# Turning the probability blocks of a sparse-attention layer with a scaled diagonal in place of a scaled block and a transpose

## The chip, the cores and the metric

The kernel runs on one core of a Trainium2 chip. The metric is the device time of one execution in microseconds (us); the time of a kernel is the median of its runs. TensorE (PE) multiplies matrices and writes PSUM, VectorE (DVE) and ScalarE (ACT) do elementwise work, GpSimd (POOL) and SyncE (SP) mostly start transfers. PEld are TensorE's loads of the stationary operand, which overlap its products.

## The reference

One step of a two-layer decoder: a Mamba-2 layer, then a native sparse attention layer (three branches: compressed, selected, sliding window), for a prompt of 512 tokens and 8 sampled tokens against a cache of 1024. The part that matters is the attention of the prompt in the second layer, for each of 16 heads in 4 groups:

```
s_s = einsum(qg, k_sel) + tab[rel_bucket(dist_s)]
p_s = masked_softmax(s_s, ok_s)
o_s = einsum(p_s, v_sel)
...
s_w = einsum(qg, kvw[0]) + tab[rel_bucket(dist_w)]
p_w = masked_softmax(s_w, ok_w)
o_w = einsum(p_w, kvw[1])
...
mixed = einsum('btchd,bthc->bthd', o * silu(z), gate)
```

With 512 prompt tokens the selected and the window branch both see every earlier token, so each is a causal softmax over up to 512 keys. The softmax's denominator and the branch's gate are one factor for each query and head.

## The kernel before

All data are 32-bit floats in one tile called arena (in SBUF) and one called psum. The program has a block for each engine, written out by hand with semaphores; each engine works through its own list in order. The sparse layer for the prompt is a stage of four turns `turn(i)`, one for a group of four heads. Turns 0 to 2 also make the projections of the next group on TensorE (`product`, L1591, and `window_half`, L1601, both 128x260 products); the last turn has no such work and does the first pieces of the sampled tokens instead (`first_sequence`).

The second half of a turn is a loop over k of 16 steps (`for k in range(NK + 2)`). A step is two heads (e = 0, 1) of one branch and one block `a` of 128 queries out of four; it sees `n = (a + 1) * 128` keys. So the steps come in four cycles of a = 0, 1, 2, 3. For one step the work goes:

- TensorE multiplies queries and keys (L1706), 128 queries by n keys for each head.
- VectorE adds the bias, takes the row's maximum (L1970) and negates it (L1975).
- ScalarE makes the exponentials and their sum (L1831), in the buffer `s_sb`, rows = queries.
- VectorE takes the reciprocal of the sum (L1956) and multiplies the row by it and by the gate (L1958), in place, n columns wide, once for each head; it posts `n_ready`.
- TensorE turns each 128x128 block (L1737 calls `tr`, L328), a + 1 blocks for each head, 2(a + 1) for the step: 2, 4, 6 and 8 in a cycle, 80 in a turn, 320 in the stage.
- VectorE (head 0, L1949) and ScalarE (head 1, L1823) copy the turned blocks out of PSUM.
- After every fourth step TensorE multiplies them by the values (L1723), and VectorE multiplies by the SiLU gate and adds up (L1941, L1942).

In its list TensorE has, at iteration k, the scores of step k, one or two products of the next group, every fourth time L1723, and then the turning of step k - 1. VectorE has, at iteration k, the copy of step k - 2, reciprocal and scaling of step k - 1, and the maximum of step k.

`tr` passes the data as the stationary operand and a constant unit matrix `ident` as the moving one, as a transpose. The prompt's work in the first layer holds an ordinary 32-bit product of the same size, L726: four products of a 128x128 stationary operand with 128 columns.

Of the kernel before, what the change touches and what calls it, by code (L numbers as in the profile page):

```python
# [19 lines left out]
P = 128  # L20
# [131 lines left out]
class Arena:  # L152
# [5 lines left out]
    def take(self, n):  # L158
        a = self.at
        self.at += n  # L160
        assert self.at <= self.size, (self.at, self.size)
        return self.block[:, a:a + n]
# [18 lines left out]
def _build(nc, io, ctx):  # L181
# [17 lines left out]
    take = arena.take  # L199
    psum = ctx.enter_context(nc.psum_tensor("psum", [P, 8, 512], F32))  # L200
# [17 lines left out]
    ident, ones = const("ident"), const("ones")  # L218
# [108 lines left out]
    def tr(out, in_, k):  # L327
        return nc.tensor.transpose(out, in_, ident[0:k, 0:k])  # L328
# [12 lines left out]
    for lo, hi in pieces:  # L341
        jobs.append((lambda b, lo=lo, hi=hi: [nc.tensor.matmul(b[0:NH, 0:hi - lo], rel[0:33, :], cb[0:33, lo:hi],
                                                               start=True, stop=True)],
# [1028 lines left out]
    s_sb = [shared[:, j * SEQ:(j + 1) * SEQ] for j in range(4)]  # L1372
# [22 lines left out]
    den = take(32)  # L1395
    rden = take(2)

    sum_rows = mixed[:, 6:8].rearrange("p k t -> p (k t)")
    w_sums = [room.rearrange("p (k n) -> p k n", k=4) for room in (sum_rows[:, 0:512], sum_rows[:, 512:1024], take(512))]

# [42 lines left out]
    with nc.Block() as block:  # L1443
# [113 lines left out]
        def _(pe):  # L1557
# [63 lines left out]
            def turn(i, more=True, first=False):  # L1621
# [16 lines left out]
                for c in range(3):  # L1638
                    mm = tr(psum[0:NB, 5, c * P:(c + 1) * P], kvraw[:, c, SEQ:T], P)
# [4 lines left out]
                for j in range(16):  # L1644
                    for t in range(2):
                        mm = nc.tensor.matmul(psum[t * 32:t * 32 + NCP, 6, 0:P],
                                              kcs[:, t, 2 * j:2 * j + 16 * (NCP - 1) + 1:16], w1[:, t, j, :],
                                              start=(j == 0), stop=(j == 15))
# [44 lines left out]
                for k in range(NK + 2):  # L1693
                    if k < NK:
                        hp, r, a = step(k)
                        n = (a + 1) * P
                        for e in range(2):
                            u = 2 * k + e
                            lo = slice(e * 64, e * 64 + 64)
                            if u >= 3:  # L1700
                                pe.wait_ge(s_out.sem, s_out.at(i, u - 2))
                            if u == 0:
                                pe.wait_ge(ld_dup, i * 64 + 64)
                            if u == 2:
                                pe.wait_ge(oc_out.sem, oc_out.at(i, 1))
                            nc.tensor.matmul(psum[:, 2 + u % 3, 0:n], qT[lo, hp, a * P:(a + 1) * P], kd[lo, r, 0:n],  # L1706
                                             start=True, stop=True).then_inc(s_full.sem, 1)
                    if more and k in pieces:
                        for p, m in PIECES[pieces.index(k)]:
                            if p is None:  # L1710
                                window_half(i + 1, m)
                            else:
                                product(i + 1, p, m)
                    if k >= 5 and k % 4 == 1:
                        w = (k - 5) // 4
                        r = step(4 * w)[1]
                        pe.wait_ge(pt_dve.sem, pt_dve.at(i, 4 * w + 4))
                        pe.wait_ge(pt_act.sem, pt_act.at(i, 4 * w + 4))
                        if w:
                            pe.wait_ge(of_out.sem, of_out.at(i, w))  # L1720
                        for b in range(4):
                            for e in range(2):
                                mm = nc.tensor.matmul(psum[e * 64:e * 64 + 64, 7, b * P:SEQ], vtok[:, b, 1 + r, DH:P],  # L1723
                                                      p_row(e, b), start=(b == 0), stop=(b == 3))
                        mm.then_inc(pv_done.sem, 1)
                    if 1 <= k <= NK:
                        a = step(k - 1)[2]
                        for e in range(2):
                            v = 2 * (k - 1) + e
                            pe.wait_ge(n_ready.sem, n_ready.at(i, v + 1))  # L1730
                            if v == 0:
                                pe.wait_ge(oc_out.sem, oc_out.at(i, 1))
                            if k >= 2:
                                w = pt_act if e else pt_dve
                                pe.wait_ge(w.sem, w.at(i, k - 1))
                            for b in range(a + 1):
                                mm = tr(psum[:, 5 + e, b * P:(b + 1) * P], s_sb[v % 4][:, b * P:(b + 1) * P], P)  # L1737
                            mm.then_inc(pt_full.sem, 1)
                    if not more:
                        first_sequence(k)  # L1740
# [117 lines left out]
        def _(dve):  # L1858
# [27 lines left out]
            def turn(i, more=True):  # L1886
# [8 lines left out]
                s = Steps(dve, dve_nsa)  # L1895
# [40 lines left out]
                for k in range(NK + 3):  # L1936
                    if k >= 6 and k % 4 == 2:
                        w = (k - 6) // 4
                        hp, r, _a = step(4 * w)
                        dve.wait_ge(pv_done.sem, pv_done.at(i, w + 1))  # L1940
                        s.link(nc.vector.tensor_tensor(mixt, psum[:, 7, :], zs2[:, 2 * (1 + r) + hp, 0:SEQ], ALU.mult))  # L1941
                        s.link(nc.vector.tensor_tensor(row(hp), row(hp), mixt, ALU.add), of_out)  # L1942
                    if 2 <= k <= NK + 1:
                        a = step(k - 2)[2]
                        v = 2 * (k - 2)
                        dve.wait_ge(pt_full.sem, pt_full.at(i, v + 1))
                        if k >= 6 and a == 0:
                            dve.wait_ge(pv_done.sem, pv_done.at(i, (k - 2) // 4))
                        s.post(nc.vector.tensor_copy(p_block(0, a),  # L1949
                                                     psum[:, 5, 0:(a + 1) * P].rearrange("p (b q) -> p b q", q=P)), pt_dve)  # L1950
                    if 1 <= k <= NK:
                        hp, r, a = step(k - 1)
                        v = 2 * (k - 1)
                        n = (a + 1) * P
                        dve.wait_ge(p_ready.sem, p_ready.at(i, v + 2))
                        s.link(nc.vector.reciprocal(rden, den[:, v:v + 2]))  # L1956
                        for e in range(2):
                            s.post(nc.vector.tensor_scalar(s_sb[(v + e) % 4][:, 0:n], s_sb[(v + e) % 4][:, 0:n], rden[:, e:e + 1],  # L1958
                                                           gtok[:, a, bass.ds(i * 4 + 2 * hp + e, 1), 1 + r],
                                                           ALU.mult, ALU.mult), n_ready)  # L1960
                    if k < NK:
                        hp, r, a = step(k)
                        n = (a + 1) * P
                        for e in range(2):
                            u = 2 * k + e
                            if u >= 4:
                                dve.wait_ge(pt_full.sem, pt_full.at(i, u - 3))
                            dve.wait_ge(s_full.sem, s_full.at(i, u + 1))
                            dve.sem_inc(carrier, 1)
                            nc.vector.tensor_tensor_reduce(out=s_sb[u % 4][:, 0:n], in0=psum[:, 2 + u % 3, 0:n],  # L1970
                                                           in1=strip[:, 2 * hp + e, n - 1::-1], scale=1.0, scalar=-3e38,
                                                           op0=ALU.add, op1=ALU.max, accum_out=top[:, u:u + 1])\
                                .then_inc(top_done.sem, 1)
                            dve.wait_ge(top_done.sem, top_done.at(i, u + 1))
                            s.post(nc.vector.tensor_scalar(ntop[:, u:u + 1], top[:, u:u + 1], -1.0, None, ALU.mult), s_out)  # L1975
                    if more and k in pieces:
                        for p, m in PIECES[pieces.index(k)]:
                            if p is not None and m not in (0, 2):
                                block_sum(i + 1, p, (1, 3, 4, 5, 6).index(m))
                    if not more and k in (0, 4, 7):  # L1980
                        for t in {0: (0, 1), 4: (2,), 7: (3,)}[k]:
                            order_pairs(dve, 0, 0, t, 128)
# [690 lines left out]
```

## Time and profile before

| | |
|---|---|
| runs | 1551.9, 1545.27, 1551.28 us, median 1551.28 |
| the profiled execution | 1555.97 us, its span 1554.4 us |
| busy, share of the span | PE 90%, PEld 70%, DVE 53%, ACT 34%, POOL 7% |
| mean granted TensorE clock | 0.948 of full speed |
| the attention loops of the four turns (us from the span's start) | about 782 to 863, 911 to 996, 1042 to 1125, 1164 to 1246 |

The profile lists for each instruction when it ran, and for an engine's idle time what ended it. A time such as 1.04 us beside x8 is the stretch from the start of the first to the end of the last of eight instructions in a row.

### The profile page before, as it was taken

Reading aid. Unit: us, or ns where it says so; the run is one execution under the profiler, and the core shown is the slowest. Engines: PE = TensorE matmul, PEld = TensorE weight load, DVE = VectorE, ACT = ScalarE, POOL = GpSimd, SP = SyncE. Lnnn points to the kernel's source line nnn. Section 1 sums busy time; section 2 is a strip of 40 time slices with the busy share of each in tenths; the row PEclk is TensorE's granted clock in tenths of the full one; section 3 lists DMA queues with packets and bytes.
Section 4 is the critical chain, followed back from the end, with each engine's and each line's share of the span. In section 5 each row is a group of like instructions: output and inputs, shape, how many; then the busy total and the mean of one; then the engine's idle time right before and its main releaser. Section 6 shows DMA issues by size and latency. Waiting matters only on the chain. (4 is left out here: it accounts for less than half of the span.)

```text
span 1554.4 us, 22902 instructions
## 1 busy us (share of the span) xinstructions
PE 1401.5 (90%) x7776; PEld 1089.0 (70%) x7776; DVE 821.0 (53%) x2026; ACT 525.3 (34%) x968; POOL 106.5 (7%) x147
## 2 busy tenths in 40 slices
PE   6979989999989788989999899899877789999998
PEld 2868778778877677868866777676564566677676
DVE  2137577668568710143368267447717446556553
ACT  4132442442443211110333323323335434444412
POOL 0011121121121100001000000000000000000000
PEclk7989999999999989989999999899878889999999
DMA  6065555556445419022510620521143066676501
GB/s 185 4 190 164 167 174 155 174 177 199 138 166 165 141 55 250 22 61 58 140 42 25 140 69 1 122 69 41 46 107 99 9 166 170 173 193 176 192 13 55
DMA packets 143208, 182.25 MB, mean 117 GB/s; under 512 B 46964, under 2 KB 104748, under 8 KB 142780
## 3 DMA queue, kind: packets, MB, share of 16 engines
q1 hardware_dynamic: 131768, 141.31, 31.8%
q0 software_dynamic: 11344, 39.79, 9.2%
q8 instruction: 45, 0.74, 0.2%
q14 instruction: 51, 0.42, 0.1%
HBM read 158.93 MB, written 26.52 MB: 119 GB/s over the span
## 5 line engine op out<-in xcount | busy, mean ns | idle before, releaser
L275 PE MATMUL psum<-arena 128*128 128x260 f32 x1536 | 353.0, 387 | 8.4 <-DMA arena<-in_ssd_w_in 8.4
L275 PEld LDWEIGHTS psum<-arena 128*128 128x128 f32 x1536 | 290.6, 191 | 57.3 <-DMA arena<-in_ssd_w_in 8.8
L1591 PE MATMUL psum<-arena 128*128 128x260 f32 x1120 | 264.1, 391 | 3.8 <-PEq L191 2.5
L328 PE MATMUL psum<-arena 128*128 128x128 f32 (+10 forms) x1372 | 189.2, 280 | 76.6 <-DVE arena L1958 32.3
L1591 PEld LDWEIGHTS psum<-arena 128*128 128x128 f32 x1120 | 210.1, 191 | 49.5 <-issue 12.4
L328 PEld LDWEIGHTS psum<-arena 128*128 128x128 f32 (+10 forms) x1372 | 147.8, 143 | 132.7 <-issue 41.9
L1831 ACT ACTIVATE arena<-arena 128x128 f32<-128x128 f32 (+3 forms) x128 | 71.9, 562 | 161.4 <-DVE arena L1975 156.7
L1882 DVE TENSOR_TENSOR arena<-psum,arena 128x260 f32<-128x260 f32 x100 | 42.7, 427 | 149.0 <-PE psum L1591 148.0
L1217 PE MATMUL psum<-arena 128*128 128x252 f32 x512 | 118.5, 385 | 1.8 <-ACT arena L1212 1.8
L1217 PEld LDWEIGHTS psum<-arena 128*128 128x128 f32 x512 | 95.8, 192 | 15.3 <-ACT arena L1212 2.4
L1077 PE MATMUL psum<-arena 128*128 128x260 f32 x400 | 92.1, 394 | 4.8 <-PEq L600 4.8
L1077 PEld LDWEIGHTS psum<-arena 128*128 128x128 f32 x400 | 78.6, 197 | 18.2 <-issue 5.5
L903 DVE SCALAR_TENSOR_TENSOR arena<-arena 128x512 f32<-128x512 f32 x96 | 71.7, 747 | 22.6 <-ACT arena L812 18.3
L1970 DVE CUSTOM_DVE_ANT_0 arena<-psum,arena 128x128 f32<-128x128 f32 (+3 forms) x128 | 62.4, 488 | 20.9 <-issue 14.2
L283 ACT ACTIVATE arena<-psum 128x520 f32<-128x520 f32 x48 | 28.9, 601 | 117.6 <-PE psum L275 117.5
L1706 PE MATMUL psum<-arena 64*128 64x128 f32 (+3 forms) x256 | 59.4, 495 | 0.7 <-DVE arena L1932 0.7
L2070 PE MATMUL psum<-arena 128*128 128x256 f32 (+1 forms) x256 | 58.7, 386 | 0.0
L1958 DVE TENSOR_SCALAR arena<-arena 128x128 f32<-128x128 f32 (+3 forms) x128 | 51.5, 444 | 8.5 <-DVE arena L1956 7.9
L1124 DVE TENSOR_TENSOR arena<-psum,arena 128x520 f32<-128x520 f32 x8 | 5.6, 700 | 94.2 <-PE psum L1077 94.2
L2070 PEld LDWEIGHTS psum<-arena 128*128 128x128 f32 x256 | 47.8, 190 | 7.5 <-issue 0.4
L1723 PE MATMUL psum<-arena 128*64 128x512 f32 (+3 forms) x256 | 46.8, 516 | 4.4 <-issue 2.1
L925 DVE SCALAR_TENSOR_TENSOR arena<-arena 128x520 f32 (+1 forms) x16 | 24.2, 1549 | 47.8 <-ACT arena L870 47.8
(301 smaller groups left out, 1676.5 us busy)
## 6 DMA issues: line engine op xcount, KB each, us to landing
arena<-in_cache_kv SPq DMA_DIRECT2D x128, 256.0 KB, 4.5
arena<-in_ssd_w_in SPq DMA_DIRECT2D x16, 1024.0 KB, 5.4
arena<-in_nsa_w_in SPq DMA_DIRECT2D x16, 1024.0 KB, 5.3
arena<-scr_rows POOLq DMA_DIRECT2D x16, 520.0 KB, 6.7
arena<-in_ssd_w_in SPq DMA_DIRECT2D x16, 512.0 KB, 5.5
arena<-scr_rows POOLq DMA_DIRECT2D x8, 1024.0 KB, 6.6
arena<-in_state_ssm POOLq DMA_DIRECT2D x16, 512.0 KB, 6.4
arena<-scr_bc SPq DMA_DIRECT2D x16, 512.0 KB, 4.7
```

Of the source, the lines that this page charges most:

```text
L275: mm = nc.tensor.matmul(psum[:, b + h, 0:HALF], w[:, k, n % 2 * P:(n % 2 + 1) * P], xn[:, k, h * HALF:(h + 1) * HALF], start=(k == 0), sto ...
L328: return nc.tensor.transpose(out, in_, ident[0:k, 0:k])
L903: nc.vector.scalar_tensor_tensor(act_[:, c, 0:SEQ], raw[:, c, k:k + SEQ], w, act_[:, c, 0:SEQ], ALU.mult, ALU.add)
L1077: mm = nc.tensor.matmul(psum[:, n % 2 * 2 + h, 0:HALF], rooms[n // 2 % 2][:, k, n % 2 * P:(n % 2 + 1) * P], src[:, k, h * HALF:(h + 1) * H ...
L1217: mm = nc.tensor.matmul(out, w1[:, t, j, :], kct_s[:, t, j % 8, :, j // 8:j // 8 + NCS], start=(j == 0), stop=(j == 15))
L1591: mm = nc.tensor.matmul(half_bank(bank), w[:, k, :], x[:, k, :], start=(k == 0 and m in (0, 1, 3, 4)), stop=(k == 3), skip_group_check=m i ...
L1706: nc.tensor.matmul(psum[:, 2 + u % 3, 0:n], qT[lo, hp, a * P:(a + 1) * P], kd[lo, r, 0:n], start=True, stop=True).then_inc(s_full.sem, 1)
L1723: mm = nc.tensor.matmul(psum[e * 64:e * 64 + 64, 7, b * P:SEQ], vtok[:, b, 1 + r, DH:P], p_row(e, b), start=(b == 0), stop=(b == 3))
L1831: nc.scalar.activation(s_sb[u % 4][:, 0:n], s_sb[u % 4][:, 0:n], ACT.Exp, bias=ntop[:, u:u + 1], accum_out=den[:, u:u + 1]).then_inc(p_rea ...
L1958: s.post(nc.vector.tensor_scalar(s_sb[(v + e) % 4][:, 0:n], s_sb[(v + e) % 4][:, 0:n], rden[:, e:e + 1], gtok[:, a, bass.ds(i * 4 + 2 * hp ...
L1970: nc.vector.tensor_tensor_reduce(out=s_sb[u % 4][:, 0:n], in0=psum[:, 2 + u % 3, 0:n], in1=strip[:, 2 * hp + e, n - 1::-1], scale=1.0, sca ...
L2070: mm = nc.tensor.matmul(psum[:, bank, 0:T - FH if half else FH], w_out[n // 4][:, k, n % 4 * P:(n % 4 + 1) * P], mixed[:, k, cols], start= ...
```

## The change

VectorE no longer scales the probabilities. It writes, for each head of a step, a 128x128 diagonal: the constant unit matrix with each row multiplied by that query's reciprocal and gate, in one of four new buffers `scaled_one`. TensorE then turns a block by an ordinary product: the block is the stationary operand, as before, and the diagonal is the moving operand in place of the unit matrix, so that the product is the turned block with its columns scaled. The semaphores and the order of all waits stay.

```diff
+    scaled_one = [take(P) for _ in range(4)]
...
-                                mm = tr(psum[:, 5 + e, b * P:(b + 1) * P], s_sb[v % 4][:, b * P:(b + 1) * P], P)
+                                mm = nc.tensor.matmul(psum[:, 5 + e, b * P:(b + 1) * P], s_sb[v % 4][:, b * P:(b + 1) * P],
+                                                      scaled_one[v % 4], start=True, stop=True)
...
-                        n = (a + 1) * P
                         dve.wait_ge(p_ready.sem, p_ready.at(i, v + 2))
                         s.link(nc.vector.reciprocal(rden, den[:, v:v + 2]))
                         for e in range(2):
-                            s.post(nc.vector.tensor_scalar(s_sb[(v + e) % 4][:, 0:n], s_sb[(v + e) % 4][:, 0:n], rden[:, e:e + 1],
+                            s.post(nc.vector.tensor_scalar(scaled_one[(v + e) % 4], ident, rden[:, e:e + 1],
                                                            gtok[:, a, bass.ds(i * 4 + 2 * hp + e, 1), 1 + r],
                                                            ALU.mult, ALU.mult), n_ready)
```

On TensorE, in turn 0, from the scores of step 3 to those of step 5, the kernel before has these instructions (x8 are the eight blocks of step 3):

```order
L1706 MATMUL psum<-arena 128x512 x2
L328 MATMUL psum<-arena 128x128 x6
L1706 MATMUL psum<-arena 128x128 x2
L1601 MATMUL psum<-arena 128x260 x8
L328 MATMUL psum<-arena 128x128 x8
L1706 MATMUL psum<-arena 128x256 x2
```

In the changed kernel the same place reads:

```order
L1708 MATMUL psum<-arena 128x512 x2
L1739 MATMUL psum<-arena 128x128 x6
L1708 MATMUL psum<-arena 128x128 x2
L1603 MATMUL psum<-arena 128x260 x8
L1739 MATMUL psum<-arena 128x128 x8
L1708 MATMUL psum<-arena 128x256 x2
```

Nothing has changed its place or its number; the turning instructions stand on a line of their own now, and are products.

On VectorE, at a step with a = 2, the kernel before has the copy of the step ahead of it, the reciprocal and the two scalings (the rows in between set registers):

```order
L1949 COPY arena<-psum 128x2x128
L1956 RECIPROCAL arena<-arena 128x2
L149 REGISTER_ALU
L1958 ISA
L1958 TENSOR_SCALAR arena<-arena 128x384
L1958 ISA
L1958 TENSOR_SCALAR arena<-arena 128x384
```

In the changed kernel it has:

```order
L1952 COPY arena<-psum 128x2x128
L1958 RECIPROCAL arena<-arena 128x2
L149 REGISTER_ALU
L1960 ISA
L1960 TENSOR_SCALAR arena<-arena 128x128
L1960 ISA
L1960 TENSOR_SCALAR arena<-arena 128x128
```

Only the width of the two multiplications is another: 128 columns at each step, where it was 128, 256, 384 or 512.

## Rows read from the trace of the kernel before

**Rows 1.** Page, busy time and instructions of each engine over the span.

```profile
PE 1401.5 (90%) x7776; PEld 1089.0 (70%) x7776; DVE 821.0 (53%) x2026; ACT 525.3 (34%) x968; POOL 106.5 (7%) x147
```

**Rows 2.** Windows, loops of turns 2 and 3: length, busy (instructions), clock, DMA share, GB/s.

```profile
1045.00:1114.00 69.00, 66.09 (x335) 45.64 (x335) 53.68 (x177) 26.45 (x80) 2.93 (x6) 1.00 0.08 23
1164.00:1246.00 82.00, 63.55 (x306) 40.64 (x304) 49.37 (x172) 36.65 (x94) 0.00 (x0) 0.83 0.20 55
```

**Rows 3.** Timeline of TensorE in turn 2: start, length, line, operands [idle before].

```profile
1057.42 0.87 PE L328 MATMUL psum<-arena 128*128 128x128 f32 x6
1058.22 0.80 PE L1706 MATMUL psum<-arena 64*128 64x128 f32 x4
1058.94 3.78 PE L1601 MATMUL psum<-arena 128*128 128x260 f32 x16
1062.56 1.04 PE L328 MATMUL psum<-arena 128*128 128x128 f32 x8
```

**Rows 4.** Timeline of TensorE in the first layer, at full and at half clock.

```profile
451.74 1.06 PE L726 MATMUL psum<-arena 128*128 128x128 f32 x8
452.63 3.68 PE L275 MATMUL psum<-arena 128*128 128x260 f32 x16
...
509.87 1.92 PE L726 MATMUL psum<-arena 128*128 128x128 f32 x8
```

**Rows 5.** Groups by line and shape, VectorE, L1958: count | busy us, mean ns | idle before.

```profile
L1958 DVE TENSOR_SCALAR arena<-arena 128x512 f32<-128x512 f32 x32 | 16.1, 544 | 2.1 <-DVE arena L1956 2.0
L1958 DVE TENSOR_SCALAR arena<-arena 128x384 f32<-128x384 f32 x32 | 14.0, 478 | 2.1 <-DVE arena L1956 2.0
...
L1958 DVE TENSOR_SCALAR arena<-arena 128x256 f32<-128x256 f32 x32 | 11.8, 410 | 2.1 <-DVE arena L1956 2.0
...
L1958 DVE TENSOR_SCALAR arena<-arena 128x128 f32<-128x128 f32 x32 | 9.6, 343 | 2.2 <-DVE arena L1956 2.0
```

**Rows 6.** Timeline of TensorE at the end of turn 2's loop.

```profile
1104.89 2.38 PE L1723 MATMUL psum<-arena 128*64 128x512 f32 x16
...
1110.47 0.69 PE L328 MATMUL psum<-arena 128*128 128x128 f32 x4
...
1113.94 0.87 PE L328 MATMUL psum<-arena 128*128 128x128 f32 x6 [1.44 <-DVE arena L1958]
1117.87 1.97 PE L328 MATMUL psum<-arena 128*128 128x128 f32 x8 [3.05 <-DVE arena L1958]
1120.70 4.54 PE L1723 MATMUL psum<-arena 128*64 128x512 f32 x16 [0.87 <-ACT arena L1823]
```

**Rows 7.** Timeline of VectorE in the same stretch.

```profile
1105.09 0.43 DVE L1882 TENSOR_TENSOR arena<-psum,arena 128x260 f32<-128x260 f32 x1
...
1113.30 0.90 DVE L1958 TENSOR_SCALAR arena<-arena 128x384 f32<-128x384 f32 x2 [0.17 <-DVE arena L1956]
...
1117.19 1.00 DVE L1958 TENSOR_SCALAR arena<-arena 128x512 f32<-128x512 f32 x2 [0.17 <-DVE arena L1956]
```

**Rows 8.** Window at the end of turn 2, columns as in rows 2.

```profile
1116.00:1126.20 10.20, 7.46 (x27) 4.17 (x28) 3.19 (x7) 1.79 (x4) 0.00 (x0) 0.50 0.51 141
```

**Rows 9.** Timeline of TensorE in the last turn.

```profile
1171.67 2.65 PE L328 MATMUL psum<-arena 128*128 128x128 f32 x12 [0.27 <-DVE arena L1958]
...
1194.71 3.50 PE L328 MATMUL psum<-arena 128*128 128x128 f32 x16 [2.16 <-DVE arena L1958]
...
1204.18 0.76 PE L328 MATMUL psum<-arena 128*128 128x128 f32 x4 [1.14 <-DVE arena L1958]
...
1216.48 0.66 PE L328 MATMUL psum<-arena 128*128 128x128 f32 x4 [2.07 <-DVE arena L1958]
```

**Rows 10.** Timeline of VectorE in the last turn.

```profile
1199.01 0.42 DVE L1970 CUSTOM_DVE_ANT_0 arena<-psum,arena 128x256 f32<-128x256 f32 x1 [1.61 <-issue]
...
1212.98 0.69 DVE L1970 CUSTOM_DVE_ANT_0 arena<-psum,arena 128x512 f32<-128x512 f32 x1 [5.24 <-issue]
```

## The prediction

> **What bounds the kernel now.** I read the page first. TensorE is busy for 90% of the span and VectorE for 53% [rows 1]; that is a mean, so I cut out the attention loops. The windows show two regimes: in the loop of turn 2 TensorE is busy for 66.1 of 69 us at full clock, VectorE for 53.7; in the last turn TensorE is busy for only 63.6 of 82 us at 0.83 of the clock [rows 2]. Turns 0 and 1 look like turn 2. The timeline of TensorE inside turn 2 says it again: scores, projections and turned blocks follow each other without an idle time beside them [rows 3]. There TensorE sets the pace and VectorE has room. At the end of the loop (steps 13 to 15), where no projection is left, and in the last turn, TensorE waits for VectorE's L1958 ahead of the turning: 1.44 and 3.05 us [rows 6], 2.16, 1.14 and 2.07 us [rows 9]. So the two halves of the change must be priced in different places: VectorE's saving where TensorE waits, TensorE's extra work where it doesn't.
>
> **What a turned block costs.** Before, eight turned blocks take 1.04 us and show as eight records [rows 3], about 0.11 us each from start to start. No row shows the new product, but L726 is the same thing in the first layer: 128x128 stationary, 128 moving columns, 32-bit, no transpose. The code has four of them; the trace shows eight records in 1.06 us, and the next line starts 0.89 us after the first [rows 4]. So an ordinary 32-bit product runs as two records of 0.111 us, as the eight products of L1601 show as sixteen [rows 3]. A block goes from 0.109 to 0.223 us, **+0.114 us**. At half clock a record of L726 takes 0.213 us (1.92 us for eight, less the overlap at the end) [rows 4], as one turned block does (1.97 us for eight [rows 6]): there a block costs +0.213 us. The bounds: nothing, if it runs as one record; or 0.114 us for all 320 blocks with nothing hidden, 36.5 us.
>
> The Trainium skill speaks against this change: "Perfetto Trace Analysis", section Transposes, asks that a logical transpose be run as one and not as a standard matmul, and "TensorE: Matmul & The Clock Gate", section Terms, calls the transpose mode four times faster for 32-bit data. By that factor the sum below would be about +86 us, an estimate, against +27 by the rows, which show a factor of two [rows 3, 4].
>
> **What VectorE saves.** The scaling takes 343, 410, 478 and 544 ns at 128, 256, 384 and 512 columns [rows 5]. All become 343 ns, since the width sets the time and the shape of the operands stays; reading the constant unit matrix in place of its own output is the same access. A cycle of four steps saves 2 x (67 + 135 + 201) ns = 0.81 us, the sixteen cycles 12.9 us. That is the most that can come back, and only where VectorE sets the pace. No wait is added: TensorE's wait for `n_ready` now also covers the exponentials, which VectorE has waited for itself. Four buffers rotate with the four of `s_sb`, and VectorE's wait for the older turning stands ahead as before. The copies L1949 and L1823 read blocks of the same size; no transfer changes.
>
> **The sum, place by place.**
>
> - *Turns 0 to 2, steps 0 to 11.* TensorE has no idle time, so each of 3 x 20 blocks lands in full, and VectorE's saving buys nothing: 3 turns x 60 x 0.114 = **+20.5 us**.
> - *Turns 0 to 2, steps 12 to 15.* From 1105.09 us on VectorE works without a real gap through sums, scalings and maxima [rows 7]; TensorE's extra time at steps 12, 13 and 14 (12 blocks, 1.4 us) lies beside the 1.44 and 3.05 us it waits [rows 6]. The scalings of steps 13 and 14 bring step 15 forward by 0.13 + 0.27 us, and its own first scaling ends 0.20 us sooner: 0.6 us. Then eight blocks at half clock [rows 6, 8] cost 8 x 0.213 = 1.7 us, and what is late next is the copy and the product with the values behind them. Net +1.1, three times: **+3.3 us**.
> - *Last turn.* TensorE's time counts only where VectorE then waits for the next scores: behind step 1 (4 blocks at half clock, +0.85), step 7 (8 at half clock, +1.7; VectorE then idles 1.61 us [rows 10]), step 9 (4, +0.46, followed by a piece of the sampled tokens, which VectorE sits out for 5.24 us [rows 10]), step 11 (8, half of them beside a wait for ScalarE: +0.7) and step 15 (+1.7) [rows 9]; together 5.4. Blocks of other steps lie beside VectorE's chain. Of VectorE's 3.2 us in this turn I count 1.9 in stretches where it sets the pace. **+3.6 us**.
>
> Sum +27.4 us. On the profiled execution that is 1555.97 + 27.4 = 1583 us. That execution lies 4.7 us above the median of the runs; a median of the new kernel's runs should lie 27.4 above 1551.28, so **1579 us**. A change under about 0.5% (7.8 us) can't be told from none here. If the step is right within its own unknowns (the last turn's +3.6 could be 1 to 6, the tails 0 to 5) this case spans 1573 to 1584.
>
> **Rivals.**
>
> 1. *The clock stays up at the ends of the turns.* Step 14's and 15's turning get twice the records, and the waits around them shrink from 1.44 + 3.05 us by some 1.4 us of work and 0.6 of saving; the clock that now falls to half for 10.2 us [rows 8] may not fall. Then step 15 gives -0.6 us in place of +1.1, and the product with the values takes 2.4 us in place of 4.5 [rows 6]: -1.7 - 2.2 = -3.9 in each of three turns, and about 1.5 us in the last turn. 27.4 - 11.7 - 1.5 = +14, 1565 us. For it: before, the idle is long and the work between is short. Against: 2 us waits remain, and such waits stand ahead of half clock in the last turn too. The Trainium skill ("TensorE: Matmul & The Clock Gate", Part 4) says that transposes do not raise the clock as matmuls do, which would favour this rival; no row here tells it apart. Chance 0.15.
> 2. *Nothing is hidden.* VectorE's chain turns out to follow TensorE in the tails and the last turn as well: 320 x 0.114, plus 0.1 for each of the 44 blocks at half clock, = +41, 1592 us. Against: the waits of [rows 6, 9]. Chance 0.10.
> 3. *Not slower: a product with a diagonal costs one record.* Then only VectorE's saving is left where TensorE waits: 0.6 us in each of three tails and 1.9 in the last turn, -3.7: 1548 us, no change that can be told. It decides from an extra of about 3.7 / 236 = 0.016 us for a block downward (the 180 + 24 blocks that count in the three turns and 32 in the last). Against: L726 and L1601 show two records for every 32-bit product [rows 3, 4]. Chance 0.03.
> 4. *Four times.* The product streams each block in four passes of 0.109 us, as long as four turned blocks, 0.436 us, +0.327. By the same places: 180 x 0.327 = 59, tails 3 x (8 x 3 x 0.213 - 0.6) = 13.5, last turn 2.9 x 5.4 - 1.9 = 14: +86, 1638 us. This is the factor that the Trainium skill's Terms give. Against: the same rows. Chance 0.03.
>
> The forecast keeps 0.69. The range reaches from rival 1 to rival 2: 1564 to 1592 us. Slower by more than 0.5% are the forecast and rivals 1, 2 and 4: 0.96 with a little off for rival 1 going further than I think, 0.95; the same 0.04; faster 0.01.
>
> **What would show it.** The turning line on TensorE should have 640 records where it had 320, near 0.111 us from start to start at full clock; L1958's successor 128 times 343 ns. The loops of turns 0 to 2 should each grow by 7 to 8 us, VectorE's waits for TensorE in them too; the last turn by 2 to 6 us; nothing outside should move. I am wrong if a turned block shows one record, if its records come much slower than 0.111 us (a weight load that does not overlap), or if the windows at the ends of the turns show full clock.

## The result, and the profile after

The changed kernel takes 1564.04 us (median of 6 runs, 1562.53 to 1569.78) against 1553.09 us of the kernel before (6 runs): ratio 1.0085, 95% interval 1.0055 to 1.0115. It is slower, by 11 us between the medians and by 13 by the ratio, where 27 were forecast. The profiled execution took 1563.29 us, its span 1561.7 us, 7.3 us more than before. On the page of the changed kernel, TensorE's row and the row of the queue that loads its instructions:

```profile
PE 1418.1 (91%) x8096; PEld 1120.0 (72%) x8096; DVE 807.1 (52%) x2026; ACT 525.8 (34%) x968; POOL 106.7 (7%) x147
...
q8 instruction: 56, 0.92, 0.3%
```

TensorE has 320 records more than in [rows 1]: each of the 320 blocks is two records now. VectorE is busy for 13.9 us less; its multiplications alone make 12.5 of that (51.5 us together in [rows 5], 39.0 in the row further down), where 12.9 were worked out. The instruction queue carried 45 packets before; that is met again below.

The timeline of TensorE in turn 2, as in [rows 3], one cycle's steps 2 and 3:

```profile
1068.25 1.60 PE L1739 MATMUL psum<-arena 128*128 128x128 f32 x12
1069.79 0.49 PE L1708 MATMUL psum<-arena 64*128 64x128 f32 x4
1070.21 3.78 PE L1603 MATMUL psum<-arena 128*128 128x260 f32 x16
1073.83 1.95 PE L1739 MATMUL psum<-arena 128*128 128x128 f32 x16
```

Eight blocks take 1.95 us in place of 1.04: +0.91, the 0.114 us for a block that L726 gave. The four records of scores between them take 0.49 us, where [rows 3] has 0.80. Before, VectorE's L1975, which frees the bank of PSUM that the scores of the second head need, still ran beside them:

```profile
1058.22 0.80 PE L1706 MATMUL psum<-arena 64*128 64x128 f32 x4
1058.32 0.15 DVE L1975 TENSOR_SCALAR arena<-arena 128x1 f32<-128x1 f32 x1
```

The group of VectorE's multiplications, as in [rows 5]:

```profile
L1960 DVE TENSOR_SCALAR arena<-arena 128x128 f32<-128x128 f32 x128 | 39.0, 345 | 8.9 <-DVE arena L1958 7.9
```

All 128 take 345 ns, as forecast. The ends of turns 1 and 2 on TensorE, as in [rows 6]:

```profile
993.70 2.83 PE L1739 MATMUL psum<-arena 128*128 128x128 f32 x16 [1.99 <-DVE arena L1960]
997.40 4.43 PE L1725 MATMUL psum<-arena 128*64 128x512 f32 x16 [0.87 <-ACT arena L1826]
1003.73 8.97 PE L1593 MATMUL psum<-arena 128*128 128x260 f32 x32 [1.90 <-issue]
...
1129.56 1.60 PE L1739 MATMUL psum<-arena 128*128 128x128 f32 x12 [0.97 <-DVE arena L1960]
1133.15 2.05 PE L1739 MATMUL psum<-arena 128*128 128x128 f32 x16 [1.99 <-DVE arena L1960]
1136.06 2.37 PE L1725 MATMUL psum<-arena 128*64 128x512 f32 x16 [0.87 <-ACT arena L1826]
```

At the end of turn 2 the eight blocks of step 15 take 2.05 us and the product with the values 2.37 us: full clock, where [rows 6] has 1.97 us for half the records and 4.54 us, at half clock. At the end of turn 1 the clock fell in the midst of the sixteen records. The wait ahead of step 15 shrank from 3.05 to 1.99 us. And at 1003.73, where turn 2 begins, TensorE stands idle for 1.90 us for nothing that the trace shows; the kernel before has no idle time there. The last turn, as in [rows 9]:

```profile
1182.96 2.07 PE L1739 MATMUL psum<-arena 128*128 128x128 f32 x8
...
1205.08 2.05 PE L1739 MATMUL psum<-arena 128*128 128x128 f32 x16 [1.50 <-DVE arena L1960]
...
1213.97 1.16 PE L1739 MATMUL psum<-arena 128*128 128x128 f32 x8 [0.80 <-DVE arena L1960]
...
1226.48 1.16 PE L1739 MATMUL psum<-arena 128*128 128x128 f32 x8 [1.51 <-DVE arena L1960]
```

Step 7 (1205.08) runs its sixteen records in 2.05 us, at full clock; before, the step and eight other transposes took 3.50 us at half clock.

I cut the stage by TensorE's timeline: a turn runs from its first scores to those of the next (the last one to the first product of the next stage), its loop to the scores of step 13, its end from there to the last product with the values, and the rest is the stretch to the next turn's loop.

| us | loops of turns 0, 1, 2 | their ends | the rests behind them | last turn | sum |
|---|---|---|---|---|---|
| before | 59.8, 61.5, 59.8 | 22.0, 22.9, 22.9 | 47.2, 46.7, 39.4 | 84.2 | 466.3 |
| after | 65.2, 65.2, 65.2 | 20.0, 23.1, 20.2 | 48.3, 51.2, 37.5 | 79.7 | 475.5 |
| change | +14.5 | -4.5 | +3.7 | -4.5 | +9.2 |
| forecast | +20.5 | +3.3 | 0 | +3.6 | +27.4 |

So it was not one thing: the loops cost less than I thought, the ends and the last turn gained where I forecast a loss, and the rests lost something that I had not seen. The span grew by 7.3 us, so the stages outside these four turns were 1.9 us shorter in this profile, where nothing was changed.

### The profile page after: what moved, and what is told of

Read it like the earlier page. It is cut to its first block and busy times, and to the rows that moved or that the text cites. A ratio compares the mean times of both kernels' runs of the same rounds, so it can differ in the third digit from the quotient of the medians.

```text
span 1561.7 us, 23542 instructions
## 1 busy us (share of the span) xinstructions
PE 1418.1 (91%) x8096; PEld 1120.0 (72%) x8096; DVE 807.1 (52%) x2026; ACT 525.8 (34%) x968; POOL 106.7 (7%) x147
## 5 line engine op out<-in xcount | busy, mean ns | idle before, releaser
L275 PEld LDWEIGHTS psum<-arena 128*128 128x128 f32 x1536 | 290.3, 191 | 56.9 <-DMA arena<-in_ssd_w_in 8.6
L1593 PEld LDWEIGHTS psum<-arena 128*128 128x128 f32 x1120 | 211.9, 193 | 53.3 <-issue 14.1
L328 PE MATMUL psum<-arena 128*128 128x128 f32 (+9 forms) x1052 | 134.8, 273 | 41.4 <-ACT arena L867 9.3
L328 PEld LDWEIGHTS psum<-arena 128*128 128x128 f32 (+9 forms) x1052 | 108.4, 139 | 69.8 <-issue 27.7
L1739 PEld LDWEIGHTS psum<-arena 128*128 128x128 f32 x640 | 80.0, 195 | 44.6 <-DVE arena L1960 26.5
L1739 PE MATMUL psum<-arena 128*128 128x128 f32 x640 | 88.8, 286 | 22.4 <-DVE arena L1960 21.9
L1217 PEld LDWEIGHTS psum<-arena 128*128 128x128 f32 x512 | 94.6, 189 | 14.8 <-ACT arena L1212 2.4
L1077 PEld LDWEIGHTS psum<-arena 128*128 128x128 f32 x400 | 79.9, 200 | 18.8 <-issue 5.5
L1708 PE MATMUL psum<-arena 64*128 64x128 f32 (+3 forms) x256 | 54.4, 495 | 0.7 <-DVE arena L1935 0.7
L2072 PEld LDWEIGHTS psum<-arena 128*128 128x128 f32 x256 | 47.8, 190 | 7.6 <-issue 0.4
L1826 ACT ACTIVATE arena<-psum 128x128 f32<-128x128 f32 (+1 forms) x64 | 27.4, 428 | 65.5 <-PE psum L1739 65.5
```

Of the source, the lines that this page charges most:

```text
L275: mm = nc.tensor.matmul(psum[:, b + h, 0:HALF], w[:, k, n % 2 * P:(n % 2 + 1) * P], xn[:, k, h * HALF:(h + 1) * HALF], start=(k == 0), sto ...
L1077: mm = nc.tensor.matmul(psum[:, n % 2 * 2 + h, 0:HALF], rooms[n // 2 % 2][:, k, n % 2 * P:(n % 2 + 1) * P], src[:, k, h * HALF:(h + 1) * H ...
L1217: mm = nc.tensor.matmul(out, w1[:, t, j, :], kct_s[:, t, j % 8, :, j // 8:j // 8 + NCS], start=(j == 0), stop=(j == 15))
L1593: mm = nc.tensor.matmul(half_bank(bank), w[:, k, :], x[:, k, :], start=(k == 0 and m in (0, 1, 3, 4)), stop=(k == 3), skip_group_check=m i ...
L1739: mm = nc.tensor.matmul(psum[:, 5 + e, b * P:(b + 1) * P], s_sb[v % 4][:, b * P:(b + 1) * P], scaled_one[v % 4], start=True, stop=True)
L2072: mm = nc.tensor.matmul(psum[:, bank, 0:T - FH if half else FH], w_out[n // 4][:, k, n % 4 * P:(n % 4 + 1) * P], mixed[:, k, cols], start= ...
```

## The experiments

The theory after the result, **clock by work**: the second record costs what it should where TensorE sets the pace; at the ends of the turns and in the last turn TensorE's clock stays up because TensorE has more to do there. Its rivals: **clock by waits** (it stays up because VectorE's narrower scaling shortens TensorE's waits), and **clock by kind** (products hold it up, transposes don't). The time at half clock is worked out from the windows' mean clock over the four turns: length x (1 - clock) x 2, the clock being the last column but two, where 1.00 is full (2.4 GHz) and 0.50 half (1.2 GHz). Its two digits leave about 5 us open either way over windows of this length. For the kernel before and the changed one:

```profile
782.60:1248.90 466.30, 415.65 (x2247) 297.69 (x2245) 268.85 (x840) 165.77 (x420) 15.56 (x43) 0.92 0.25 64
780.10:1255.60 475.50, 433.56 (x2566) 328.66 (x2565) 258.28 (x840) 166.33 (x420) 15.15 (x43) 0.96 0.25 63
```

That is 466.3 x 0.08 x 2 = 75 us at half clock before and 475.5 x 0.04 x 2 = 38 us after.

**The kernel before and the changed one once more.** 

> The kernel before once more, unchanged, for a second profile. If the half clock at the ends of its turns is its own, all three take 22 to 23 us at half clock again and the last turn about 84 us. If it was chance, one or more of them show full clock and about 20 to 21 us.

> The changed kernel once more, unchanged, for a second profile. If the clock at the ends of the turns depends on the kernel alone, turns 0 and 2 end at full clock (20 us) and turn 1 at half (23 us), as in the first profile. If it also depends on where in the run a stretch falls against the chip's own times, another pattern shows, with the loops of turns 0 to 2 at 65.2 us in either case, and the time moves by 2 to 6 us with it.

The kernel before, unchanged, took 1556.42 us; the window over its four turns, and its timeline at the end of turn 1:

```profile
779.50:1249.20 469.70, 419.05 (x2246) 299.73 (x2245) 268.95 (x840) 165.78 (x420) 15.52 (x43) 0.91 0.25 64
```

```profile
988.20 4.53 PE L1723 MATMUL psum<-arena 128*64 128x512 f32 x16 [0.87 <-ACT arena L1823]
992.66 5.90 PE L1591 MATMUL psum<-arena 128*128 128x260 f32 x24
```

It spends 85 us at half clock, its turns end in 21.9, 22.9 and 22.9 us, its last turn takes 84.1 us, as in the first profile. There is no wait ahead of turn 2. The changed kernel took 1565.06 us, with loops of 65.2 us and a last turn of 79.9 us; its turns ended in 20.0, 23.1 and 23.0 us, where the first profile had 20.0, 23.1 and 20.2. Its window:

```profile
778.40:1257.20 478.80, 436.51 (x2566) 329.86 (x2564) 258.29 (x840) 166.33 (x420) 15.11 (x42) 0.95 0.25 63
```

That is 48 us at half clock. So the loops and the last turn of the changed kernel come out the same again, and whether the clock stays up at a turn's end is not settled by the kernel alone: here it fell at the end of turn 2. Over four profiles with all 320 products (these two, and two below) five of twelve ends took about 20 us; with the two mixtures below that have the same ends it is eight of eighteen. Of nine ends in kernels with the old ones none did.

**One half: the product alone.**

```diff
-                                                      scaled_one[v % 4], start=True, stop=True)
+                                                      ident, start=True, stop=True)
...
-    s.post(nc.vector.tensor_scalar(scaled_one[(v + e) % 4], ident, rden[:, e:e + 1],
+    s.post(nc.vector.tensor_scalar(s_sb[(v + e) % 4][:, 0:(a + 1) * P], s_sb[(v + e) % 4][:, 0:(a + 1) * P], rden[:, e:e + 1],
```

> One half alone: TensorE turns each block by an ordinary product with the constant unit matrix, VectorE scales the rows in place over their full width as before. Theory 'clock by work' (the loops of turns 0 to 2 pay for the second record, some 5.4 us each, and the ends of the turns and the last turn win it back in part because TensorE has more work there and its clock stays up): only VectorE's saving is lost against the changed kernel, about 0.4 to 0.6 us at each turn's end and 2 us in the last turn, so 3 to 5 us above the changed kernel, 1567 to 1570 us, with turns ending at full clock about as often. Rival 'clock by waits' (the clock stays up because VectorE's narrower scaling shortens TensorE's waits): the half clock is back as in the kernel before, the ends of the turns at half clock in all three and the last turn half clocked for over 20 us; 1575 to 1582 us.

1571.61 us, ratio 1.0121 (1.0093 to 1.015): +18.8 us, between the two forecasts. The window and the end of turn 2:

```profile
780.20:1266.40 486.20, 441.23 (x2567) 334.65 (x2565) 270.49 (x840) 166.14 (x420) 15.17 (x43) 0.94 0.24 62
```

```profile
1132.65 1.60 PE L1739 MATMUL psum<-arena 128*128 128x128 f32 x12 [1.22 <-DVE arena L1960]
1136.57 2.86 PE L1739 MATMUL psum<-arena 128*128 128x128 f32 x16 [2.32 <-DVE arena L1960]
1140.30 4.40 PE L1725 MATMUL psum<-arena 128*64 128x512 f32 x16 [0.87 <-ACT arena L1826]
```

TensorE spends 58 us at half clock, less than the 75 to 85 of the kernel before and more than the 38 to 48 of the changed one. The ends take 22.1, 23.6 and 23.7 us: the clock fell at all three, so that here "clock by work" missed too, which had turns ending at full clock about as often. The last turn takes 84.2 us, as before to a tenth: the second records, which I had priced at +5.4 us there, made it no longer, and less of it ran at half clock (17 us in place of 27, by the windows further down).

**The other half: the narrow multiplication alone.** The edit takes the product line back to `tr(...)` and leaves VectorE's diagonal.

> The other half alone: VectorE writes the 128-column diagonals, TensorE transposes the blocks as before; nothing scales the probabilities, so this kernel leaves out the multiplication by reciprocal and gate. Theory 'clock by work': VectorE's saving alone, where TensorE waits, 0.6 us at each turn's end and about 2 us in the last turn, and the clock falls as in the kernel before: 3 to 5 us below it, 1548 to 1550 us. Rival 'clock by waits': the ends of the turns stay at full clock as in the changed kernel, and with no second record to pay for the time is 12 to 18 us below the kernel before, 1535 to 1541 us.

1545.33 us, ratio 0.9958 (0.9938 to 0.9978): -6.5 us. The window and the end of turn 2:

```profile
779.30:1238.20 458.90, 410.39 (x2246) 293.78 (x2245) 256.85 (x840) 165.57 (x420) 15.07 (x43) 0.93 0.25 65
```

```profile
1111.04 0.87 PE L328 MATMUL psum<-arena 128*128 128x128 f32 x6 [1.31 <-DVE arena L1959]
1114.59 1.96 PE L328 MATMUL psum<-arena 128*128 128x128 f32 x8 [2.68 <-DVE arena L1959]
1117.42 3.78 PE L1725 MATMUL psum<-arena 128*64 128x512 f32 x16 [0.87 <-ACT arena L1825]
```

The clock falls at each end (21.3, 22.1, 21.5 us; half clock 64 us in all), so VectorE's narrower scaling alone does not hold it: "clock by waits" falls as the whole account, as "clock by work" did with the product alone. But the last turn takes 79.6 us, 4.6 less than before, more than the 1.9 I had counted and more than the 3.2 that VectorE's own saving could give. The windows of the last turn, of the kernel before, the product alone, the narrow multiplication alone and the changed kernel:

```profile
1164.67:1248.88 84.21, 63.09 (x307) 40.67 (x305) 50.76 (x174) 36.65 (x94) 0.04 (x1) 0.84 0.19 53
1182.16:1266.36 84.20, 67.89 (x386) 49.93 (x385) 50.86 (x174) 36.88 (x94) 0.04 (x1) 0.90 0.20 53
1158.66:1238.23 79.57, 59.81 (x307) 38.35 (x305) 47.57 (x174) 36.32 (x94) 0.04 (x1) 0.86 0.20 59
1175.91:1255.61 79.70, 64.68 (x387) 46.94 (x385) 47.88 (x174) 36.63 (x94) 0.04 (x1) 0.94 0.21 57
```

That is 27, 17, 22 and 10 us at half clock: each half of the change shortens it, and both together shorten it most. The times add up: +18.8 - 6.5 = +12.3 us, and the whole change gives +11 to +13, so that within the intervals they ask for no interplay.

**Transposes in place of products.** Each block is transposed twice into the same place:

```diff
-                                mm = nc.tensor.matmul(psum[:, 5 + e, b * P:(b + 1) * P], s_sb[v % 4][:, b * P:(b + 1) * P],
-                                                      scaled_one[v % 4], start=True, stop=True)
+                                for _again in range(2):
+                                    mm = tr(psum[:, 5 + e, b * P:(b + 1) * P], s_sb[v % 4][:, b * P:(b + 1) * P], P)
```

> As the changed kernel, but each block is transposed twice into the same place in place of the one product, so that TensorE has two records of 0.109 us where the product has two of 0.111; the multiplication by reciprocal and gate is left out. Theory 'clock by work', if any work of the array counts: the same as the changed kernel within 0.5%, 1560 to 1568 us, half-clock stretches about as long. Rival 'clock by kind' (products hold the clock up, transposes do not): the loops of turns 0 to 2 grow by the same 5.4 us each, but the ends of the turns and the last turn run at half clock as before; 1572 to 1582 us.

1560.95 us, ratio 1.007 (1.0047 to 1.0093), as "clock by work" has it. A cycle's step 3, the end of turn 1 and the start of turn 2, and the window:

```profile
837.89 1.91 PE L328 MATMUL psum<-arena 128*128 128x128 f32 x16
...
987.41 1.96 PE L328 MATMUL psum<-arena 128*128 128x128 f32 x16 [2.07 <-DVE arena L1960]
990.24 2.38 PE L1725 MATMUL psum<-arena 128*64 128x512 f32 x16 [0.87 <-ACT arena L1826]
997.79 9.98 PE L1593 MATMUL psum<-arena 128*128 128x260 f32 x32 [5.17 <-issue]
```

```profile
775.00:1247.40 472.40, 426.44 (x2566) 319.42 (x2564) 258.06 (x840) 166.10 (x420) 15.06 (x42) 0.97 0.25 64
```

All three ends run at full clock (19.9, 20.1, 20.1 us), the last turn takes 78.2 us, half clock is 28 us: in this profile transposes hold the clock up at least as well as products. "Clock by kind" falls. This kernel differs from the one with the narrow multiplication alone only in the second transpose of each block, so it is that work which took half clock from 64 to 28 us. The loops take 64.7 us each, nearly those of the changed kernel: it is the second pass that costs, not the arithmetic. The wait ahead of turn 2 is here too, 5.17 us.

So more work on TensorE counts, and so does VectorE's saving. Both shorten TensorE's wait ahead of step 15 at the ends: it is 3.05 us before, 2.68 with the narrow multiplication alone and 2.32 with the product alone, and the clock fell at all fifteen ends with these waits; it is 2.07 with two transposes, where it fell at none of three, and 1.99 in the changed kernel, where it fell at some and not at others. These runs do not separate the work from the wait that it fills, and why the clock falls at one end and not at another with the same wait stays open.

**The product only where TensorE waits.** Steps 12 to 15 of turns 0 to 2 and the whole last turn use diagonal and product, all other steps scale in place and transpose:

```diff
+                                if not more or k - 1 >= 12:
                                     mm = nc.tensor.matmul(...)
+                                else:
+                                    mm = tr(...)
...
+                            wide = s_sb[(v + e) % 4][:, 0:(a + 1) * P]
+                            out, src = (scaled_one[(v + e) % 4], ident) if not more or k - 1 >= 12 else (wide, wide)
```

> A mixture: steps 0 to 11 of turns 0 to 2, where TensorE has no idle time, scale in place and transpose as the kernel before; steps 12 to 15 of those turns and the whole last turn use the diagonal and the product. Theory 'clock by work': the loops cost what they cost before (about 59.8 us each up to step 13), the ends of the turns gain 2 to 3 us where the clock stays up, the last turn gains 4 to 5 us: 5 to 12 us below the kernel before, 1541 to 1548 us. If the price of the loops was not the second record, the loops stay near 65.2 us and the time stays near the changed kernel's.

1542.86 us, ratio 0.994 (0.9918 to 0.9962): 9.3 us below the kernel before by the ratio. The end of turn 0 and the window:

```profile
854.40 2.05 PE L1740 MATMUL psum<-arena 128*128 128x128 f32 x16 [1.99 <-DVE arena L1965]
857.18 2.38 PE L1725 MATMUL psum<-arena 128*64 128x512 f32 x16 [0.73 <-issue]
```

```profile
779.80:1237.10 457.30, 416.13 (x2386) 307.97 (x2385) 263.37 (x840) 165.81 (x420) 15.11 (x43) 0.96 0.26 65
```

The loops are back at 59.8 us, the ends take 20.0, 23.0 and 21.7, the last turn 79.3. No wait stands ahead of turn 2, and the instruction queue carried 46 packets. This version beats both kernels, the one before by 0.6%.

Its two parts alone, by the condition `not more` and by `more and k - 1 >= 12`:

> The diagonal and the product in the last turn alone; turns 0 to 2 scale in place and transpose as the kernel before. If the gain of the mixture is that of the last turn (84.2 to 79.3 us) alone, this is 4 to 6 us below the kernel before, 1545 to 1547 us, and the ends of turns 0 to 2 stay at half clock (22 to 23 us). If the turns' ends carry half of the mixture's gain, it is 3 to 5 us above the mixture.

> The diagonal and the product in steps 12 to 15 of turns 0 to 2 alone; the last turn and all other steps as the kernel before. Theory: the ends of the turns take 20 to 23 us, by whether the clock stays up, in place of 22 to 23: 1 to 5 us below the kernel before, 1546 to 1550 us, a last turn of about 84 us. If the gain of the mixture was all in the last turn: no difference from the kernel before, within 2 us.

With the last turn alone the kernel takes 1547.33 us, ratio 0.9983 (0.9963 to 1.0002), its last turn 79.3 us, its ends 22.7 to 22.9. With the ends alone it takes 1546.53 us, ratio 0.9971 (0.9953 to 0.999), its ends 20.0, 20.2 and 23.1, its last turn 84.0. Together that is -2.6 - 4.5 = -7.1 us, within the interval of the mixture's -9.3. In the traces both parts carry the gain; in the time that of the last turn alone is not clear of none, and that its 4.9 us show as only 2.6 I cannot explain beyond the spread of the runs.

**The wait ahead of turn 2.** Turns 1 and 2 of TensorE are a loop; I wrote them out:

```diff
-            with pe.Fori(1, G - 1) as i:
+            for i in range(1, G - 1):
                 turn(i)
```

> The changed kernel with turns 1 and 2 of TensorE written out one after the other in place of a loop; every instruction of the work stays. Theory 'code': the 320 products have made TensorE's loop body longer, its instructions are loaded again at the jump from turn 1 to turn 2 (56 packets on that queue where there were 45), and TensorE waits there for 1.9 us with the clock falling behind it, so the stretch from the end of turn 1's attention to turn 2's first scores takes 51.2 us in place of 46.7. Without the jump it should take 46.5 to 48 us, with no idle time ahead of turn 2's first projection, and the kernel should be 3 to 5 us below the changed one, 1559 to 1562 us. If the wait has another cause (a late weight, VectorE), the stretch stays at 51 us and the time at the changed kernel's.

> The changed kernel, unchanged, timed on the same chip for the comparison with the one without the loop: 1562 to 1566 us, a ratio of 1.007 to 1.010 to the kernel before, the stretch behind turn 1 at 51 us with its wait, at least one of the three turns ending at full clock (20 us).

Without the loop: 1561.86 us, ratio 1.006 (1.0038 to 1.0081); with it, on the same chip: 1564.72 us, ratio 1.0071 (1.0048 to 1.0093). The same place without the loop:

```profile
994.99 2.37 PE L1725 MATMUL psum<-arena 128*64 128x512 f32 x16 [0.73 <-issue]
997.29 5.54 PE L1593 MATMUL psum<-arena 128*128 128x260 f32 x24
```

The wait is gone, and the rest behind turn 1 takes 47.3 us in place of 51.2 and 51.6 in the first two profiles of the changed kernel. The third, timed here, had the wait too (1.75 us), but a rest of 48.3 us and not the 51 expected, since there the clock stood at full all through the rest; and none of its turns ended at full clock (21.6, 23.0 and 23.0 us), where at least one was expected. Without the loop the ends took 21.6, 20.0 and 20.0 us. So the wait comes with the jump back. In the time of the kernel the gain is 1.7 to 2.9 us, where 3 to 5 were expected, and smaller than the intervals: shown in the trace, not in the median.

In the profiles with the wait the instruction queue moved 56 packets, in the kernel before and in the mixtures, which have none, 45 or 46, of some 16 KB each (0.92 MB / 56); without the loop it moved 53, so the number alone does not tell. When they were moved does. In the changed kernel's first profile, from 998 to 1004 us, around the wait, and from 998 to 1125 us, the second pass of the loop:

```profile
q8 instruction: 2, 0.03, 4.1%
...
q8 instruction: 9, 0.15, 0.6%
```

The kernel before moved no packet on this queue from 970 to 1120 us: its second pass ran with what was already there. The Trainium skill, "Runtime: NRT & Kernel Launch", section Instruction fetch mechanics, says that code comes in blocks of 16 KiB and that a jump to code no longer held waits for a load; these packets and the kernel without the loop agree with it.

## Why the prediction was right, and where not

- **The price of a block** was right: two records, +0.114 us, from L726 and not from the transpose. The factor of four that the Trainium skill gives for the transpose mode ("TensorE: Matmul & The Clock Gate", section Terms) is not here: a product takes two records of 0.11 us, a turned block took one. The rule of the Trainium skill against a standard matmul for a transpose ("Perfetto Trace Analysis", section Transposes) held in the loops, where the change loses 14.5 us, and not where TensorE waits.
- **"TensorE has no idle time" in the loops** was mis-sized: +5.4 us a turn came, 6.84 were forecast. TensorE did wait there, inside a row: the scores of steps 4, 8 and 12 took 0.80 us in [rows 3] and 0.49 now. Head 1's scores waited for VectorE to free a bank of PSUM (its L1975 ended 0.25 us after the row began), and a row that merges several instructions hides a short wait between them. Three such rows give 0.93 us a turn; the rest of the 1.4 I find in the scores of step 2 (1.18 to 1.02 us) and in waits of up to 0.24 us ahead of the turning. Turn 1 of the kernel before also held a short half clock, so that it grew by 3.7 only.
- **The ends of the turns**, +3.3 forecast, came at -4.5 in the first profile and at less in others. The chain was right (TensorE's wait fell from 3.05 to 1.99 us, the extra records lay in it); the step that failed is "eight blocks at half clock": in five of twelve ends the clock did not fall. That work and shorter wait together keep it up more often is shown (none of nine ends with the old ones, eight of eighteen with the new); which of the two does it is not.
- **The last turn**, +3.6 forecast, came at -4.5. The two sizes behind it both failed: the second records, put at +5.4, cost 0.0 alone, and VectorE's saving, put at -1.9, gave -4.6 alone. I had priced both at the clock of the kernel before, and each of them changes the clock: 27 us at half clock before, 17 with the products alone, 22 with the saving alone.
- **The rests** were put at nothing; the longer code of the loop costs a wait at the jump of 1.75 to 2.3 us in the changed kernel, in two of three profiles with a half clock behind it, and the stretch behind turn 1 takes 48.3 to 51.6 us where the kernel before took 46.7 and 48.6.
- **Rivals.** The first one (the clock stays up, 1565 us, chance 0.15) met the time, by its mechanism only in part: it counted on all three ends, and gave the last turn 1.5 us where the clock and VectorE gave 8.1 over my sum. Rivals 2 to 4 fell with the loops at +5.4 us.
- **The range** held the time, 1564.04 us against a lower end of 1564, and that is luck: the forecast itself, 1579, is 15 us too high. The direction and the price of the second record were foreseen; of the +27.4 us less than half came, since three places of the sum were too high or had the wrong sign, and the place put at nothing gave +3.7 back. Two sums of the working are also off, without effect on this: 5.4 - 1.9 in the last turn is 3.5, not 3.6, and the forecast with rivals 1, 2 and 4 makes 0.97, not 0.96.

## What to carry to other kernels

Price an edit where it runs: a product with a diagonal in place of scaling and transpose loses where TensorE sets the pace and gains where TensorE waits for the scaling, and choosing by place beat both kernels here. Read the mean length of a row against its records before calling an engine without idle time, since a merged row can hide a wait of 0.3 us. Where TensorE's clock is at half, an edit can change the clock itself, so price it at both levels; and watch the instruction queue when a hand-written loop's body grows.

## What the runs showed of the hardware

- Work that is useless to the result, a second transpose, ran for nothing where the clock would have been at half: the last turn took 78.2 us with each block transposed twice, 79.6 with each transposed once, VectorE doing the same. The Trainium skill ("TensorE: Matmul & The Clock Gate", Part 4) says of a transpose that "it doesn't count as PE-busy the same way"; here all three ends of turns stayed at full clock with transposes alone in place of the products, and a second transpose for each block took half clock from 64 to 28 us, so this case does not bear that out.
- A second record of 0.11 us for each block made a loop's code long enough to be loaded again at its jump (nine packets in the second pass, where the shorter loop had none), with 1.75 to 5.2 us of idle TensorE in every profile that had the products or double transposes at every step of that loop.
